# A hybrid encoder layer on one core: first layer norm from transposed blocks, all three with their root on 128x5 numbers, GpSimd out of them

## The chip, the cores and the metric

The kernel runs on one core of a Trainium2 chip. The metric is the device time of one execution in microseconds (us), lower is better. Before the change three runs took 3006.20, 3010.51 and 3011.99 us, so the median is 3010.51 us.

Names used below: TensorE is PE in the profile (PEld its weight loads), VectorE is DVE, ScalarE is ACT, GpSimd is POOL, and SyncE is SP. "q" behind an engine is its sequencer, which issues DMAs.

## The reference, cut to what matters

One layer of a chunk-streaming encoder is applied to 512 prompt tokens and 64 sample tokens, all of width 2048, in float32:

```
h  = LN0(x)
z  = h @ w_in                     # queries, keys, values of two kinds of attention, and a gate
h  = LN1(a*h + concat(oA, oB) @ w_o)
h  = LN2(a*h + relu(h @ w_up)^2 @ w_down)
h  = h + sigmoid(h @ w_pg + b_pg) * (p @ w_pe)

LN(v) = (v - mean(v)) * rsqrt(var(v) + 1e-5) * g + b      # over the 2048 features of a token
```

a is 2 to the power of 1/4. Attention A looks back 128 positions and has rotary positions and sinks, attention B looks back over everything with a forget gate; the sample tokens also read caches. Keys and values are outputs too.

## The kernel before, in words

**Layout.** All 576 tokens are handled together. Activations lie with features on partitions: `acc` holds 16 tiles of 128 features x 576 tokens. A product takes its weights 128 x 128 at a time and streams 288 tokens twice. For precision each float32 operand is split into a rounded part and a remainder (`x_hi`, `x_lo`; `w_hi`, `w_lo`), and `products` (L337 to L346) adds hi*hi, hi*lo and lo*hi, six matmuls of 128x288 in all.

**Weight stream.** SP fetches 394 units of 128x1024 weights in program order into a ring of four slots (L325 to L333). For each unit ACT rounds it to `w_hi` (`split`, L667) and DVE subtracts to get `w_lo` (`split`, L969). Each engine's program is written out by hand; `Ahead.upto(u)` says at which place of an engine's program the splits up to unit u are made. An engine runs its instructions strictly in that order.

**Order of the work.** LN0; a group of four output tiles worked on together (`quad`, L364: for each feature tile c it needs `x_lo` of c, and multiplies it into all four); attention A; attention B; `w_o`; LN1; a quad of `w_up`, then 16 blocks of up and down projections (a down block is 16 output tiles of 24 matmuls, two for each weight unit); the product `p @ w_pe`, which fills 16 tiles copied by ACT to `pe_out`; LN2; a quad and 12 tiles of `w_pg`; the stores.

**The three norms.** The mean is over partitions, which DVE can't sum over. All three go alike, in five steps:

1. *Shift.* PE multiplies feature tile 0 by a matrix of 1/2048 (`ln_shift`, L393); DVE takes 16 times that as `SH` (`ln_take_shift`, L975), a rough mean of each token.
2. *Centre and sum.* For each tile DVE subtracts `SH` (`ln_center`, L980, L981), ACT squares it into the single buffer `WK` (`ln_square`, L673, L676), DVE adds the square to `S2` (`ln_add`, L983, L987), and GpSimd adds the tile to `S1` (`ln_sum`, L1356, L1363). ACT may write `WK` again only when DVE has added the square before.
3. *Sums over partitions.* PE multiplies `S1` and `S2` by the 1/2048 matrix (`ln_sums`, L398, L403), which gives each token's mean and mean square on all 128 partitions, 576 tokens wide.
4. *Root.* `ln_finish` (L989) and ACT's `ln_root` (L678): DVE makes the variance in three passes over 128x576 numbers (L991 to L995), ACT takes exp(-0.5 ln) (L681, L683, with an activation table load before each), DVE makes one Newton step in three passes (L998 to L1002).
5. *Apply.* For each tile c the mean is subtracted and the result multiplied by the root (`ln_apply`, L1004, L1013); ACT scales and shifts (L697) and rounds to `x_hi` (L700), DVE makes `x_lo` (L1019). In LN0 and LN2 the subtraction is GpSimd's (L1370), in LN1 DVE's (L1009), and there GpSimd writes the residual a*h back to `acc` (L1374).

For LN0, steps 1 and 2 stand at the start of the program with nothing beside them. For LN1 they are spread over the `w_o` tiles, for LN2 over the last down block, where DVE's program has for every pair of tiles a `w_lo`, and for each tile `acc += tile` (`residual`, L1239, L1245), a centring of the tile before and an `S2` addition. Before the `w_o` tiles DVE also rebuilds h as `x_hi + x_lo` in a ring of three buffers (L1229), and GpSimd copies it to `acc` (L1519) once `acc` has been split as operand (L1223).

## Time and profile before

| what | value |
|---|---|
| runs shown | 3006.20, 3010.51, 3011.99 us (median 3010.51) |
| span of the profiled execution | 2998.6 us, from its first instruction to its last |
| TensorE, mean granted clock | 0.985 of full speed |
| PE busy | 2830.7 us, 94% of the span |
| DVE busy | 1283.9 us, 43% |
| ACT busy | 854.8 us, 29% |
| POOL busy | 310.6 us, 10% |
| DMA | 230.71 MB, mean 77 GB/s |

The page has no time of its own for the profiled execution beside its span. The three runs lie 7.6 to 13.4 us above it, which is what lies around the first and last instruction, and run to run differences.

How to read it: PE is busy nearly everywhere, so a time that is won on another engine counts only in a stretch in which PE stands still. The profile cuts the span into 40 slices of 75 us; PE's busy tenths are 1 in the first slice, and 8 or 9 nearly everywhere else.

### The profile page before, as it was taken

Reading aid. Unit: us, or ns where it says so; the run is one execution under the profiler, and the core shown is the slowest. Engines: PE = TensorE matmul, PEld = TensorE weight load, DVE = VectorE, ACT = ScalarE, POOL = GpSimd, SP = SyncE. Lnnn points to the kernel's source line nnn. Section 1 sums busy time; section 2 is a strip of 40 time slices with the busy share of each in tenths; the row PEclk is TensorE's granted clock in tenths of the full one; section 3 lists DMA queues with packets and bytes.
Section 4 is the critical chain, followed back from the end, with each engine's and each line's share of the span. In section 5 each row is a group of like instructions: output and inputs, shape, how many; then the busy total and the mean of one; then the engine's idle time right before and its main releaser. Section 6 shows DMA issues by size and latency. Waiting matters only on the chain.

```text
span 2998.6 us, 51516 instructions
## 1 busy us (share of the span) xinstructions
PE 2830.7 (94%) x20869; PEld 2751.4 (92%) x20869; DVE 1283.9 (43%) x1694; ACT 854.8 (29%) x1361; POOL 310.6 (10%) x305
## 2 busy tenths in 40 slices
PE   1889999999999979999999999999999999998898
PEld 0868899999889979999999999999999999998898
DVE  8654434334453384333333333333333333346732
ACT  3534434334332253112211211221122122214521
POOL 6210012112211140000000000000000000004200
PEclk8989999999999989999999999999999999999999
DMA  3201122222212222222222222222222222221231
GB/s 121 75 28 35 40 82 78 80 77 77 69 50 84 84 64 78 79 85 80 83 78 86 84 85 83 80 79 84 85 78 84 79 85 85 85 74 61 83 119 52
DMA packets 65270, 230.71 MB, mean 77 GB/s; under 512 B 9280, under 2 KB 10176, under 8 KB 64576
## 3 DMA queue, kind: packets, MB, share of 16 engines
q1 hardware_dynamic: 57312, 211.31, 22.0%
q0 software_dynamic: 6160, 15.41, 1.6%
q8 instruction: 160, 2.62, 0.4%
q10 hardware_dynamic: 1616, 1.18, 0.1%
q14 instruction: 22, 0.18, 0.0%
HBM read 217.71 MB, written 10.16 MB: 76 GB/s over the span
## 4 chain that ended last, share of the span: by engine, by line
PE 62%; DVE 2%; issue 1%; ACT 0%; POOL 0%; POOLq 0%; ACTq 0%; DVEq 0%
PE tile L342 60%; PE misc L342 1%; DVE acc L1013 0%; DVE x_lo L1019 0%; DVE w_lo L971 0%; DVE acc L1245 0%; DVE st L1000 0%; DVE st L1002 0%; DVE acc L1009 0%; ACT st L951 0%; DVE st L987 0%; DVE acc L981 0%; PE misc L403 0%; DVE st L998 0%; DVE st L1275 0%
## 5 line engine op out<-in xcount | busy, mean ns | idle before, releaser
L342 PE MATMUL tile<-x_hi,w_hi 128*128 128x288 f32 (+1 forms) x4000 | 885.3, 303 | 44.9 <-DVE x_lo L1019 22.2
L342 PE MATMUL tile<-x_lo,w_hi 128*128 128x288 f32 (+1 forms) x4000 | 859.5, 297 | 0.0
L342 PE MATMUL tile<-x_hi,w_lo 128*128 128x288 f32 (+1 forms) x4000 | 858.8, 296 | 0.0
L342 PEld LDWEIGHTS tile<-x_hi,w_hi 128*128 128x128 f32 (+1 forms) x4000 | 641.4, 189 | 74.4 <-issue 67.1
L342 PEld LDWEIGHTS tile<-x_lo,w_hi 128*128 128x128 f32 (+1 forms) x4000 | 645.5, 189 | 1.2
L342 PEld LDWEIGHTS tile<-x_hi,w_lo 128*128 128x128 f32 (+1 forms) x4000 | 645.1, 189 | 1.3
L665 ACT ACTIVATE w_hi<-w_raw 128x1024 fp32r<-128x1024 f32 x394 | 406.2, 1052 | 635.7 <-PE tile L342 617.6
L971 DVE TENSOR_TENSOR w_lo<-w_raw,w_hi 128x1024 fp32r<-128x1024 f32 x394 | 483.1, 1243 | 208.5 <-ACT w_hi L665 208.4
L342 PE MATMUL tile<-hid_hi,w_hi 128*128 128x288 f32 x2048 | 439.2, 296 | 3.9 <-DVE acc L1245 3.8
L342 PE MATMUL tile<-hid_lo,w_hi 128*128 128x288 f32 x2048 | 438.5, 296 | 0.0
L342 PE MATMUL tile<-hid_hi,w_lo 128*128 128x288 f32 x2048 | 438.3, 296 | 0.0
L1245 DVE TENSOR_TENSOR acc<-acc,tile 128x576 f32<-128x576 f32 x256 | 192.8, 753 | 418.1 <-PE tile L342 418.1
L342 PEld LDWEIGHTS tile<-hid_hi,w_hi 128*128 128x128 f32 x2048 | 330.0, 189 | 5.0 <-DVE w_lo L971 4.6
L342 PEld LDWEIGHTS tile<-hid_hi,w_lo 128*128 128x128 f32 x2048 | 330.0, 189 | 0.0
L342 PEld LDWEIGHTS tile<-hid_lo,w_hi 128*128 128x128 f32 x2048 | 330.0, 189 | 0.0
L1275 DVE TENSOR_TENSOR st<-st 128x576 f32<-128x576 f32 x64 | 48.5, 758 | 519.1 <-ACT st L900 518.8
L900 ACT ACTIVATE st<-tile 128x576 f32<-128x576 f32 x62 | 40.4, 652 | 566.5 <-PE tile L342 566.5
L1358 POOL MEMSET st<- 128x576 f32 x3 | 1.7, 581 | 1510.4 <-DVE hid_lo L1277 1509.8
L1028 DVE TENSOR_REDUCE stat<-misc 128x1 f32<-128x257 f32 (+7 forms) x160 | 73.7, 461 | 187.1 <-PE misc L429 107.0
L1363 POOL TENSOR_TENSOR st<-st,acc 128x576 f32<-128x576 f32 x48 | 82.8, 1725 | 265.4 <-DVE acc L981 265.1
L712 ACT ACTIVATE f_p<-misc,stat 128x128 f32<-128x128 f32 (+2 forms) x80 | 45.7, 572 | 173.1 <-DVE stat L1028 173.1
L1277 DVE TENSOR_TENSOR hid_lo<-st,hid_hi 128x576 fp32r<-128x576 f32 x64 | 48.5, 758 | 48.1 <-ACT hid_hi L665 48.1
(197 smaller groups left out, 2079.1 us busy)
## 6 DMA issues: line engine op xcount, KB each, us to landing
w_raw<-in_w SPq DMA_DIRECT2D x394, 512.0 KB, 3.6
acc<-in_x SPq DMA_DIRECT2D x4, 1152.0 KB, 9.4
out_y<-st POOLq DMA_DIRECT2D x16, 288.0 KB, 2.7
out_fox_v<-v_t POOLq DMA_DIRECT2D x8, 288.0 KB, 2.6
out_fox_k<-k_t POOLq DMA_DIRECT2D x8, 288.0 KB, 2.4
c_t<-in_ck POOLq DMA_DIRECT2D x8, 256.0 KB, 3.0
c_v<-in_cv POOLq DMA_DIRECT2D x8, 256.0 KB, 2.9
p_raw<-in_p POOLq DMA_DIRECT2D x1, 576.0 KB, 4.2
```

What stands on the lines that cost most here:

```text
L342: ins = nc.tensor.matmul(dst[:, h, :], w, x[:, h * HALF:(h + 1) * HALF], start=first and a == 0, stop=last and a == 2)
L665: return nc.scalar.activation(out, in_, func, scale=scale)
L712: nc.scalar.activation(p[:, j % 4, 0:width], scores_ps[:, at:at + width], ACT.Exp, bias=stat[:, s, 0:1], scale=1.0, accum_out=stat[:, s, 1 ...
L900: nc.scalar.activation(halves(WK), tile_ps(n), ACT.Relu).then_inc(tile_free[n % 2], 1)
L971: V.tensor_tensor(w_lo[:, u % RING, :], w_raw[:, u % RING, :], w_hi[:, u % RING, :], ALU.subtract)\
L1028: V.reduce_max(stat[:, j % 3, 0:1], scores_ps[:, at:at + width], AX, negate=True).then_inc(negmax, 1)
L1245: V.tensor_tensor(halves(d), halves(d), tile_ps(n), ALU.add).then_inc(tile_free[n % 2], 1)
L1275: V.tensor_tensor(WK2, WK, WK, ALU.mult).then_inc(hsq_done, 1)
L1277: V.tensor_tensor(hid_lo[:, m // 4 % 2, m % 4, :], WK2, hid_hi[:, m // 4 % 2, m % 4, :], ALU.subtract)\
L1358: P.memset(S1, 0.0).then_inc(ch_pool, 1)
L1363: P.tensor_tensor(S1, S1, feature_tile(src, i), ALU.add).then_inc(ln_s1, 1)
```

## The change

- **LN0's statistics** come another way. PE transposes `acc` in blocks: 4 groups of four feature tiles x 5 blocks of tokens, 80 transposes in all, four of which fill one PSUM bank with 128 tokens x 512 features (`ln_turn`). DVE reads each of these 20 banks with one BN_STATS and joins the results with five BN_AGGR (`ln_rows`), which gives mean and variance for each token, tokens on partitions, as 128x5 numbers. Steps 1 and 2 are gone for LN0; `acc` is no longer centred by `SH`.
- **LN1 and LN2, step 3:** the product is turned round. `S1` and `S2` are the weights, 128 tokens at a time, and one column of 1/2048 streams: 10 products of one column each. Step 2 stays, with the `S1` addition on DVE.
- **Step 4, all three:** the root is taken on 128x5 numbers: ACT's Sqrt (its table loaded by a dummy instruction ahead of the wait), DVE's reciprocal and a Newton step of three tiny instructions.
- **Spread:** ten products of a value repeated over 128 columns with the identity (`ln_broadcast`) write the mean and the root back to all partitions, 576 tokens wide; ACT copies the mean to `MU`, DVE the root to `RSTD`.
- **Step 5:** DVE subtracts the mean in all three norms; ACT writes a*h to `acc` in LN1.
- **GpSimd** has no part in the norms, and ACT makes the 16 copies of h before the `w_o` tiles.
- The transposes need the identity, so its load has a semaphore of its own.

The diff, cut to its core:

```diff
+            def ln_turn():
+                pe.wait_ge(ident_landed, 16)
+                for q in range(4):
+                    pe.wait_ge(x_landed[q], 16)
+                    for tt in range(5):
+                        i, n = 5 * q + tt, token_count(tt)
+                        if i >= 8:
+                            pe.wait_ge(st_taken, i - 7)
+                        for k in range(4):
+                            ins = nc.tensor.transpose(stat_bank(i)[0:n, 128 * k:128 * k + 128],
+                                                      acc[:, 4 * q + k, 128 * tt:128 * tt + n], ident_f[:, :])
+                        ins.then_inc(st_turned, 1)
...
             def ln_sums(L):
-                for k, s in enumerate((S1, S2)):
-                    for h in range(2):
-                        ins = nc.tensor.matmul(misc_halves(1024 * k)[:, h, :], mean_w[:, :], halves(s)[:, h, :],
+                for tt in range(5):
+                    n = token_count(tt)
+                    for k, s in enumerate((S1, S2)):
+                        ins = nc.tensor.matmul(misc[0:n, 2 * tt + k:2 * tt + k + 1], s[:, 128 * tt:128 * tt + n],
+                                               mean_w[:, 0:1], start=True, stop=True)
+                ins.then_inc(ln_summed, 1)
+
+            def ln_broadcast(L, eye):
+                pe.wait_ge(ln_rstd, L + 1)
+                for tt in range(5):
+                    n = token_count(tt)
+                    for at, v in ((0, mv[0:n, tt, 0:1]), (1024, lnv[0:n, 3, tt:tt + 1])):
+                        ins = nc.tensor.matmul(misc[:, at + 128 * tt:at + 128 * tt + n], v.to_broadcast([n, 128]), eye[0:n, 0:n],
                                                start=True, stop=True)
+                ins.then_inc(ln_spread, 1)
...
             def ln_root(L):
+                nc.scalar.activation(lnv[:, 5, :], lnv[:, 4, :], ACT.Sqrt)
                 act.wait_ge(ln_var, L + 1)
-                nc.scalar.activation(WK, VAR, ACT.Ln).then_inc(ln_log, 1)
-                act.wait_ge(ln_log, L + 1)
-                nc.scalar.activation(RSTD, WK, ACT.Exp, scale=-0.5).then_inc(ln_sd, 1)
+                nc.scalar.activation(lnv[:, 2, :], lnv[:, 1, :], ACT.Sqrt).then_inc(ln_sd, 1)
+
+            def ln_mean(L):
+                act.wait_ge(ln_spread, L + 1)
+                copy(MU, misc[:, 0:TOK]).then_inc(ln_mu, 1)
...
                     copy(x_hi[:, c, :], work).then_inc(x_hi_done, 1)
+                    if scaled:
+                        copy(acc[:, c, :], work, ALPHA).then_inc(ln_scaled, 1)
...
-            for c in range(KT):
-                ln_square(0, c, acc[:, c, :])
-            ahead.upto(1)
             act.wait_ge(consts, 16 * N_CONSTS)
+            act.wait_ge(ident_landed, 16)
             copy(ident_r[:, :], ident_f[:, :]).then_inc(masks, 1)
             copy(tri_r[:, :], tri_f[:, :]).then_inc(masks, 1)
             copy(win_r[:, :], win_f[:, :]).then_inc(masks, 1)
+            act.wait_ge(zeroed_v, 2)
             ln_root(0)
+            ahead.upto(1)
+            ln_mean(0)
             ln_apply(0, 0, acc, False, U_KV)
...
+            def residual_back(c):
+                act.wait_ge(y_sum, c + 1)
+                act.wait_ge(x_ready, 2 + KT + c + 1)
+                copy(acc[:, c, :], st[:, 2 + c % 3, :]).then_inc(y_ready, 1)
...
-                if n == T_PE + 8:
+                if n == T_PE + 7:
                     ln_root(2)
+            ln_mean(2)
...
-            def ln_add(c, i=None):
+            def ln_add(c, tile, i=None):
+                dve.wait_ge(ln_cent, lin(c + 1, i, 2))
+                dve.wait_ge(ln_s1, lin(c + 1, i, 2))
+                V.tensor_tensor(S1, S1, tile, ALU.add).then_inc(ln_s1, 1)
                 dve.wait_ge(ln_sq, lin(c + 1, i, 2))
                 dve.wait_ge(ln_s2, lin(c + 1, i, 2))
                 V.tensor_tensor(S2, S2, WK, ALU.add).then_inc(ln_s2, 1)
...
+            def ln_rows():
+                for q in range(4):
+                    for tt in range(5):
+                        i, n = 5 * q + tt, token_count(tt)
+                        dve.wait_ge(st_turned, i + 1)
+                        V.bn_stats(bst[0:n, tt, 6 * q:6 * q + 6], stat_bank(i)[0:n, :]).then_inc(st_taken, 1)
+                dve.wait_ge(st_taken, 20)
+                for tt in range(5):
+                    n = token_count(tt)
+                    chain.add(V.bn_aggr(mv[0:n, tt, :], bst[0:n, tt, :]))
```

**DVE at the start of the program.** Before (rows 3 to 8 of its order; `st` is the buffer of `S1`, `S2`, `SH`, `WK`, `misc` a PSUM tensor):

```order
L977 TENSOR_SCALAR st<-misc 128x576 [waits ch_dve,ln_mm,x_landed0]
L981 TENSOR_TENSOR acc<-acc,st 128x576 [waits x_landed0,ch_dve]
L981 TENSOR_TENSOR acc<-acc,st 128x576
L987 TENSOR_TENSOR st<-st 128x576 [waits ln_s2,ln_sq]
L981 TENSOR_TENSOR acc<-acc,st 128x576
L987 TENSOR_TENSOR st<-st 128x576 [waits ln_s2,ln_sq]
```

In the changed kernel, from the last banks of transposed tokens to the first product operand (`mv` holds means and variances, `lnv` the small numbers of the root):

```order
L1052 BN_STATS bst<-tile 64x6 [waits st_turned]
L1056 BN_AGGR mv<-bst 128x2 [waits st_taken]
L1056 BN_AGGR mv<-bst 128x2 x3
L1056 BN_AGGR mv<-bst 64x2
L1058 TENSOR_SCALAR lnv<-mv 128x5 [waits ch_dve]
L1073 RECIPROCAL lnv<-lnv 128x5 [waits ln_sd]
L1075 SCALAR_TENSOR_TENSOR lnv<-lnv 128x5 [waits ch_dve]
L1077 TENSOR_TENSOR lnv<-lnv 128x5 [waits ch_dve]
L1079 SCALAR_TENSOR_TENSOR lnv<-lnv 128x5 [waits ch_dve]
L1025 TENSOR_TENSOR w_lo<-w_raw,w_hi 128x1024 [waits w_hi_done] x2
L1083 COPY st<-misc 128x576 [waits ln_spread]
L1090 TENSOR_TENSOR acc<-acc,st 128x576 [waits ln_mu,ch_dve]
```

The 16 centrings and 16 additions over 128x576 numbers are gone, and the root's instructions have 5 numbers for each partition in place of 576. The first two `w_lo` now stand behind the root.

**DVE in the last down block, one pair of tiles.** Before:

```order
L971 TENSOR_TENSOR w_lo<-w_raw,w_hi 128x1024 [waits w_hi_done]
L1245 TENSOR_TENSOR acc<-acc,tile 128x576 [waits tile_done]
L981 TENSOR_TENSOR acc<-acc,st 128x576 [waits tile_free0]
L987 TENSOR_TENSOR st<-st 128x576 [waits ln_s2,ln_sq]
L1245 TENSOR_TENSOR acc<-acc,tile 128x576 [waits tile_done]
L981 TENSOR_TENSOR acc<-acc,st 128x576 [waits tile_free1]
L987 TENSOR_TENSOR st<-st 128x576 [waits ln_s2,ln_sq]
```

In the changed kernel:

```order
L1025 TENSOR_TENSOR w_lo<-w_raw,w_hi 128x1024 [waits w_hi_done]
L1321 TENSOR_TENSOR acc<-acc,tile 128x576 [waits tile_done]
L1035 TENSOR_TENSOR acc<-acc,st 128x576 [waits tile_free0]
L1041 TENSOR_TENSOR st<-st,acc 128x576 [waits ln_s1,ln_cent]
L1044 TENSOR_TENSOR st<-st 128x576 [waits ln_s2,ln_sq]
L1321 TENSOR_TENSOR acc<-acc,tile 128x576 [waits tile_done]
L1035 TENSOR_TENSOR acc<-acc,st 128x576 [waits tile_free1]
L1041 TENSOR_TENSOR st<-st,acc 128x576 [waits ln_s1,ln_cent]
L1044 TENSOR_TENSOR st<-st 128x576 [waits ln_s2,ln_sq]
```

Each pair has two instructions more on DVE, the `S1` additions that were GpSimd's. ACT's program for the pair is the same in both: one `w_hi` and two squares.

## Rows read from the trace of the kernel before

**Rows 1.** Waits of TensorE over the whole span: us in total, times, longest us

```profile
PE misc L403 <- DVE st L987: 48.6, 2, 41.8
```

**Rows 2.** Timeline of DVE in LN0: start us, us, instruction, count, idle before

```profile
45.91 1.95 DVE L981 TENSOR_TENSOR acc<-acc,st 128x576 f32<-128x576 f32 x1
47.79 0.74 DVE L987 TENSOR_TENSOR st<-st 128x576 f32<-128x576 f32 x1
...
89.09 0.74 DVE L1013 TENSOR_TENSOR acc<-acc,st 128x576 f32<-128x576 f32 x1
```

**Rows 3.** Timeline of TensorE and of GpSimd in LN0

```profile
50.55 3.83 PE L403 MATMUL misc<-st,mean_w 128*128 128x288 f32 x8 [41.83 <-DVE st L987]
71.85 0.82 PE L342 MATMUL misc<-x_hi,w_hi 128*128 128x288 f32 x2 [17.46 <-DVE x_lo L1019]
...
57.09 29.65 POOL L1370 TENSOR_TENSOR acc<-acc,st 128x576 f32 x16 [5.83 <-DVE st L995]
```

**Rows 4.** DMA issues of the first 100 us: size, median us to landing

```profile
ident_f<-in_ident ACTq DMA_DIRECT2D x1, 64.0 KB, 6.7
...
sv<-in_swa_cv ACTq DMA_DIRECT2D x1, 64.0 KB, 16.4
```

**Rows 5.** The line that loads x: duration in ns, first and last start, landing

```profile
L323 SPq DMA_DIRECT2D acc<-in_x x4: 389/425/586, 1.0 to 2.4; - x4
...
DMA to landing us min/median/max: 5.4/9.4/13.9
```

**Rows 6.** Timeline of ACT and its queue in LN0

```profile
1.18 0.40 ACTq L735 DMA_DIRECT2D ident_f<-in_ident  x1
...
7.16 2.83 ACTq L736 DMA_DIRECT2D sv<-in_swa_cv  x1
...
51.92 1.28 ACT L681 ACT_TABLE_LOAD   x1
```

**Rows 7.** Timeline of TensorE, two places with transposes behind one another

```profile
129.53 0.60 PE L500 MATMUL misc<-ident_r,va_t 128*128 128x128 f32 x4
...
155.55 0.67 PE L461 MATMUL misc<-ident_r,s_p 128*128 128x128 f32 x2
```

**Rows 8.** Busy time by stretch; PEclk is the last but two

```profile
150.00:156.00 6.00, 4.19 (x17) 3.37 (x17) 4.83 (x8) 2.43 (x7) 0.00 (x0) 0.50 0.00 0
```

**Rows 9.** Groups of DVE instructions by shape: busy us, mean ns

```profile
L1033 DVE RECIPROCAL stat<-stat 128x1 f32<-128x1 f32 x160 | 24.6, 154 | 0.9 <-ACT f_p L712 0.5
...
L1028 DVE TENSOR_REDUCE stat<-misc 128x1 f32<-128x512 f32 x16 | 11.1, 692 | 16.5 <-PE misc L429 16.4
...
L1116 DVE RECIPROCAL acc<-acc 16x576 f32<-16x576 f32 x1 | 3.7, 3732 | 0.0
```

**Rows 10.** Timeline of LN1, TensorE and DVE

```profile
1057.26 3.94 PE L403 MATMUL misc<-st,mean_w 128*128 128x288 f32 x8 [6.80 <-DVE st L987]
1074.91 0.82 PE L342 MATMUL tile<-x_hi,w_hi 128*128 128x288 f32 x2 [13.71 <-DVE x_lo L1019]
...
1068.69 0.76 DVE L1009 TENSOR_TENSOR acc<-acc,st 128x576 f32<-128x576 f32 x1
```

**Rows 11.** Timeline of DVE in the last down block, one pair of tiles

```profile
2725.61 1.23 DVE L971 TENSOR_TENSOR w_lo<-w_raw,w_hi 128x1024 fp32r<-128x1024 f32 x1 [1.76 <-ACT w_hi L665]
...
2728.75 0.74 DVE L1245 TENSOR_TENSOR acc<-acc,tile 128x576 f32<-128x576 f32 x1
2729.42 1.33 DVE L981 TENSOR_TENSOR acc<-acc,st 128x576 f32<-128x576 f32 x1
...
2733.17 1.23 DVE L971 TENSOR_TENSOR w_lo<-w_raw,w_hi 128x1024 fp32r<-128x1024 f32 x1 [1.76 <-ACT w_hi L665]
```

**Rows 12.** Timeline of TensorE behind the last down block

```profile
2743.83 0.85 PE L342 MATMUL tile<-p_hi,w_hi 128*128 128x288 f32 x2 [4.86 <-ACT pe_out L665]
...
2763.90 0.71 PE L342 MATMUL tile<-p_hi,w_hi 128*128 128x288 f32 x2 [2.07 <-ACT pe_out L665]
...
2780.63 0.82 PE L342 MATMUL tile<-x_hi,w_hi 128*128 128x288 f32 x2 [6.96 <-DVE x_lo L1019]
```

170 lines of the change are left out of this document (78 added, 92 removed).

## The prediction

> **What bounds the kernel now.** I read the busy shares first: PE 94%. So I looked for the places where PE stands still, in the list of what PE waited for, and then went through the timelines there, engine by engine. The largest wait is `ln_sums` on DVE's `S2` [rows 1], nearly all of it at the start of the program: PE stands 41.8 us before `ln_sums` and 17.5 us more before the first product of the first quad, which starts at 71.85 [rows 3]. So LN0 costs 72 us with nothing beside it. LN1 leaves PE 6.80 and 13.71 us idle [rows 10], LN2 is mostly covered by the last down block and the `pe_out` tiles, and leaves 4.86, 2.07 and 6.96 us [rows 12]. In each, the reader is to see who releases PE: DVE, directly or through ACT.
>
> One thing more stands in LN0's rows. A DVE subtraction with two operands in SBUF takes 1.95 us while GpSimd works, and 0.74 us once GpSimd's run of 16 subtractions has ended at 86.7 [rows 2, 3]. So GpSimd's help is not free: it makes DVE, which is the bound there, slower.
>
> **The change part by part.** The profiled span is 2998.6 us, and the runs' median is 11.9 us above it. I sum differences against the span and take the same 11.9 us around it.
>
> *LN0 up to the root.* Removed: everything up to 50.55. Added: transposes. They can start when x's first part and the identity have landed, 1.18 + 6.7 = 7.9 us [rows 4, 6]. No row shows 80 of them at once. Behind one another two took 0.67 us where the granted clock was 0.50, that is 1.2 GHz, [rows 7, 8], and four took 0.60 us where the clock was full; with the last one's own length taken off (about 0.45 and 0.27 us) that is 0.21 and 0.11 us each. PE has done nothing before this, so I take 0.21: 80 x 0.21 = 16.8 us, to 24.9 with the last one's tail. x's last part lands at the latest 2.4 + 13.9 = 16.3 us [rows 5], which is earlier than PE gets to it. BN_STATS is not in the trace. Nearest is the reduction of 128x512 numbers from PSUM, 0.69 us [rows 9]; 20 of them are 13.8 us, less than the transposes, so only the last counts: 25.6. With dearer instructions DVE would set the pace: a reciprocal costs 3732/576 = 6.5 ns for each number, 3.3 us for 512 [rows 9]. That is the upper end, and I take 0.69 because BN_STATS is a reduction. Five BN_AGGR and one small addition at some 0.15 us (the 128x1 reciprocal took 0.154 [rows 9]) give the variance at 26.6.
>
> ACT is not ready earlier. It now waits for all constants ahead of the root; the last was issued at 7.16 and lands 16.4 us later, at 23.6 [rows 4, 6]. Three copies of about 1.1 us together, a table load of 1.28 us [rows 6] and a dummy of 0.2 us follow: 26.2. So transposes and constants end within half a us of each other, and either may be late without help from the other. Sqrt to 26.9, four tiny DVE instructions at 0.19 us to 27.7.
>
> *Spread.* Ten float32 products are 20 instructions. Eight of 288 columns took 3.83 us at the start [rows 3], 0.48 us each; by columns 128 are 0.21 us. Lower bound 20 x 0.21 = 4.3 us; upper bound, if a weight load can't be hidden behind so few columns, the 0.48 us of the long ones, 9.6 us. I take 4.8, to 32.6; the next two `w_lo` of DVE and `w_hi` of ACT lie beside it. The two copies of 128x576, one on ACT, one on DVE, cost 0.8 us: 33.4.
>
> *Apply.* DVE does three subtractions and three multiplications, then `x_lo`. In LN1, which has this form already, 1068.69 to 1074.91 is 6.2 us [rows 10], of which GpSimd's writing of a*h makes three instructions half a us longer; without it 5.3. The quad starts at 38.7 instead of 71.85: **-33.1 us**. Inside it PE needs 3.2 us for each c (24 matmuls at 0.133), DVE 2.7 us (2.0 us of x work and half a `w_lo`) now that nothing slows it, so the 1.4 us that PE waits there before also go: **-1.4 us**.
>
> *Before the `w_o` tiles.* GpSimd's 16 copies go to ACT, 0.68 us each. ACT has gaps of more than that beside each tile, and PE sets the pace; DVE's extra memset stands in front of the first: **+0.5 us**, bounds -0.5 and +3.
>
> *LN1.* The `S1` additions lie in the 12.8 us that PE needs for a tile. At the end DVE has two more, but loses the slow centring, so `ln_sums` starts as before. From 1057.26: twenty loads of weights for one column each, for which the eight long instructions' 3.94 us [rows 10] are the nearest price, 4.5; small copies and variance 1.0; Sqrt 0.3; Newton 0.8; spread 4.0; copies 0.9; apply 5.3. That is 16.8 against 17.65 before: **-0.9 us**. The three wide passes on either side of the root, and the second table load, were worth 8 us; turning the numbers round costs nearly all of that. Bounds -4 and +4.
>
> *LN2, last down block.* Here DVE and ACT are in a loop that PE waits for. A pair of tiles takes 2733.17 - 2725.61 = 7.56 us [rows 11] where PE's 48 matmuls need 6.4. The loop: last `S2` addition, square on ACT, then ACT's `w_hi`, then DVE's `w_lo`. ACT can't take `w_hi` earlier, since it stands behind the square in its program, so DVE is idle for 1.76 us in every pair. GpSimd leaving takes 0.58 us off one centring (1.33, others 0.75) and about 0.1 elsewhere; the two `S1` additions cost 0.67 each, the distance of two starts in [rows 11]. Net +0.7 for each pair, six pairs, and +0.2 at the tail: **+4.4 us**. This work was hidden on GpSimd, and its cover is gone.
>
> *LN2, behind it.* From 2743.83 to the quad at 2780.63 it is 36.8 us [rows 12]. The 2.07 us wait in it goes, because ACT no longer has two wide functions and two table loads between two `pe_out` copies. What is left: 14 tiles of 12 matmuls at 0.133, 22.4, and 1.5 for the low clock at their start; sums 2.4; spread 2.7; behind the last tile a copy, the copy of the mean and 5.3 of apply, 6.6 against 6.96. Together 35.6: **-1.2 us**. In the quad DVE is fast at once, and the next gap goes: **-1.6 us**.
>
> Sum: -33.1 - 1.4 + 0.5 - 0.9 + 4.4 - 1.2 - 1.6 = -33.3 us, span 2965.3, time **2977 us**.
>
> Two rules of the Trainium skill speak on single terms. The Trainium skill, "TensorE: Matmul & The Clock Gate", section "Part 4: PE-mode transpose", says that transposes don't bring up the clock as other work does. The sum already takes the low level; the other way is a rival below. The Trainium skill, "ScalarE: Activation LUTs", section "What ACT_TABLE_LOAD costs", gives 1283 ns for the load, which the trace shows too, and a drain of 1380 ns beside it, which no row of mine shows apart: by that page of the Trainium skill the first quad would start about 1 us later, and the time be 2978.
>
> **The rivals.**
>
> *Transposes bring the clock up.* For it: the clock has only two levels, and PE would be at work for 17 us on end. Against: no row has a run of transposes that raised it; in [rows 7, 8] they ran at 0.50 between other work. That is also where the rule of the Trainium skill above points. The transposes would then cost 9 us, DVE's 20 reductions would set the pace, and the constants (26.2) would become the bound; the spread would cost 2.5 instead of 4.8. Worth 0.4 + 2.3: 2974 us.
>
> *Small products are dear.* If every one of the small float32 instructions costs the long ones' 0.48 us, LN0's spread gets 4.8 us longer, LN1's sums and spread 10.7, and LN2's, at the full clock and so at half that price each, 4.5: 2977 + 20 = 2997 us.
>
> *The loop isn't longer.* If the `S1` additions fit into the 1.76 us that DVE is idle, the 4.4 us don't come: 2973 us. Against: that idle time is a wait for ACT, which waits for DVE's last instruction.
>
> *BN_STATS as dear as a reciprocal* (the slower side). With 3.3 us each, DVE ends at 8.1 + 66 = 74 instead of 25.6: +48.5 us, 3026 us. It decides from 2.5 us each, where 20 x 2.5 = 50 us is the sum of the forecast's gain of 33 us and its 17 us of transposes. Against: reductions from PSUM run at 1.35 ns for a number.
>
> *The change doesn't do what it says:* if DVE's 1.95 us had another cause than GpSimd, it would stay. The quad would go at 6.9 us for each c instead of 3.2, and LN2's with it: above 3040 us. Against: the fall to 0.74 us falls together with GpSimd's end.
>
> **How the numbers follow.** Forecast 0.50; clock comes up 0.22; small products dear 0.09; loop not longer 0.14; BN_STATS dear, or DVE slow as before, 0.03; anything else 0.02. The forecast's own bounds, the 0.21 or 0.48 us of a product, the copies before `w_o` and LN1, are -6 and +8. The range reaches from the loop case's and the clock case's lower bounds to half way into the case of dear products: 2967 to 2989. Less than 0.2% (6 us, twice the spread of the runs shown) can't be told from no change. All cases but the last give at least 17 us: faster 0.96, same 0.02, slower 0.02.
>
> **What would show it.** Right: the first product of the first quad at 37 to 41 us; the last BN_STATS at 25 to 26, each about 0.6 to 0.7 us, with DVE idle between them; DVE's two-operand instructions at 0.75 us everywhere in the norms; pairs of the last down block 8.2 to 8.3 us apart; PE idle before LN1's quad about 13 us less the small products. Wrong: BN_STATS behind one another without gaps and the end later than 28 us (DVE sets the pace); the spread longer than 6 us; pairs still 7.5 us apart; waits of PE on the last attention pair longer than before; or a norm's end that waits for ACT's constants.

## The result, and the profile after

The changed kernel takes 2955.05 us (median of four runs, 2954.74 to 2956.46) against 3008.36 for the kernel before (four runs, 3005.99 to 3011.99): ratio 0.9826, 95% interval 0.9814 to 0.9838, 53.3 us less. The forecast was 2977 (2967 to 2989): the sign was right, the gain was 22 us too small, and the result lies below the range.

The page of the changed kernel, span and busy time:

```profile
span 2954.9 us, 51431 instructions
PE 2835.8 (96%) x21021; PEld 2760.4 (93%) x21021; DVE 1244.1 (42%) x1759; ACT 856.9 (29%) x1377; POOL 120.6 (4%) x190
```

This profiled execution took 2956.46 us, so 1.6 us lie around its span. The spans differ by 43.7 us, not by 53.3; where the rest is follows below. The same places in both traces give this table (the moment is the start of an instruction, and the last column is what was gained or lost since the place above):

| up to | before | after | difference | in this part | forecast |
|---|---|---|---|---|---|
| first product of LN0's quad | 71.85 | 38.07 | -33.8 | -33.8 | -33.1 |
| `w_lo` of unit 72, before `w_o` | 819.80 | 784.80 | -35.0 | -1.2 | -1.4 |
| `w_lo` of unit 102, in the `w_o` tiles | 1041.76 | 1007.39 | -34.4 | +0.6 | +0.5 |
| first product of LN1's quad | 1074.91 | 1038.81 | -36.1 | -1.7 | -0.9 |
| `w_lo` of unit 120, ahead of the MLP loop | 1185.15 | 1151.08 | -34.1 | +2.0 | 0 |
| `w_lo` of unit 348, last down block | 2652.23 | 2604.27 | -48.0 | **-13.9** | 0 |
| first product of p behind that block | 2743.83 | 2700.38 | -43.5 | +4.5 | +4.4 |
| first product of LN2's quad | 2780.63 | 2738.17 | -42.5 | +1.0 | -1.2 |
| last `w_lo` | 2968.46 | 2924.74 | -43.7 | -1.3 | -1.6 |

The norms came out nearly as worked out. What was not foreseen stands in the MLP loop, which the change doesn't touch.

One trace on each side settles the large terms but not those of about 1 us. The stretch from LN0's quad to `w_o` took 799 us here, and 797.5 to 801.0 in the eleven traces below that have the changed norms and nothing added to LN0 on TensorE.

**LN0 after.** Timeline of TensorE and VectorE in the changed kernel (start us, us, instruction, count, idle before):

```profile
8.12 3.68 PE L415 MATMUL tile<-ident_f,acc 128*128 128x128 f32 x16 [8.12 <-DMA ident_f<-in_ident]
...
17.34 1.91 PE L415 MATMUL tile<-ident_f,acc 128*128 128x128 f32 x16
27.16 0.77 PE L441 MATMUL misc<-ident_f,mv 128*128 128x128 f32 x2 [7.90 <-DVE lnv L1079]
...
38.07 0.82 PE L354 MATMUL misc<-x_hi,w_hi 128*128 128x288 f32 x2 [6.12 <-DVE x_lo L1098]
```

```profile
19.87 2.46 DVE L1052 BATCH_NORM_STATS2 bst<-tile 128x6 f32<-128x512 f32 x4
22.37 0.74 DVE L1056 BATCH_NORM_AGGREGATE mv<-bst 128x2 f32<-128x24 f32 x5
23.15 0.17 DVE L1058 TENSOR_SCALAR lnv<-mv 128x5 f32<-128x5 f32 x1
26.22 0.19 DVE L1073 RECIPROCAL lnv<-lnv 128x5 f32<-128x5 f32 x1 [2.90 <-ACT lnv L722]
...
31.99 0.76 DVE L1083 COPY st<-misc 128x576 f32<-128x576 f32 x1 [2.46 <-PE misc L441]
32.78 0.76 DVE L1090 TENSOR_TENSOR acc<-acc,st 128x576 f32<-128x576 f32 x1
```

The first 16 transposes take 0.22 us each, the last 16 0.11: the clock came up while they ran. From then on VectorE's BN_STATS (BATCH_NORM_STATS2 in the profile) set the pace, 0.60 us from start to start, and end at 22.3. The variance is there at 23.3, and VectorE then stands for 2.90 us, because ScalarE is late. Subtractions take 0.76 us at once, where they took 1.95 in [rows 2]. Timeline of ScalarE:

```profile
23.76 0.31 ACT L705 ACTIVATE ident_r<-ident_f 128x128 fp32r<-128x128 f32 x1 [12.18 <-DMA sv<-in_swa_cv]
...
24.59 1.28 ACT L720 ACT_TABLE_LOAD   x1
25.89 0.21 ACT L720 ACTIVATE lnv<-lnv 128x5 f32<-128x5 f32 x1
26.00 0.19 ACT L722 ACTIVATE lnv<-lnv 128x5 f32<-128x5 f32 x1
```

It waits for the last constant, copies the masks, loads the table, and only then takes the root that VectorE has wanted since 23.3.

**The last down block after**, timeline of VectorE over one pair of tiles:

```profile
2681.18 1.23 DVE L1025 TENSOR_TENSOR w_lo<-w_raw,w_hi 128x1024 fp32r<-128x1024 f32 x1 [1.76 <-ACT w_hi L705]
...
2682.99 0.75 DVE L1035 TENSOR_TENSOR acc<-acc,st 128x576 f32<-128x576 f32 x1
2683.65 0.75 DVE L1041 TENSOR_TENSOR st<-st,acc 128x576 f32<-128x576 f32 x1
...
2689.50 1.23 DVE L1025 TENSOR_TENSOR w_lo<-w_raw,w_hi 128x1024 fp32r<-128x1024 f32 x1 [1.76 <-ACT w_hi L705]
```

The pair takes 8.32 us instead of 7.56 [rows 11], and the 1.76 us of waiting for ScalarE are unchanged.

**The MLP loop after.** Timeline of TensorE at the first down part of the loop, the up part behind it, and the next down part; each part is 384 matmuls. Before:

```profile
1181.81 0.42 PE L342 MATMUL tile<-hid_hi,w_hi 128*128 128x288 f32 x2
...
1233.01 0.42 PE L342 MATMUL tile<-x_hi,w_hi 128*128 128x288 f32 x2
...
1284.21 0.42 PE L342 MATMUL tile<-hid_hi,w_hi 128*128 128x288 f32 x2
```

After:

```profile
1147.74 0.43 PE L354 MATMUL tile<-hid_hi,w_hi 128*128 128x288 f32 x2
...
1198.51 0.42 PE L354 MATMUL tile<-x_hi,w_hi 128*128 128x288 f32 x2
...
1248.43 0.42 PE L354 MATMUL tile<-hid_hi,w_hi 128*128 128x288 f32 x2
```

Before, both parts take 51.20 us, 133.3 ns for each matmul. After, the down part takes 50.77 (132.2 ns) and the up part behind it 49.92 (130.0 ns). The first up part of every round, behind the loop's branch, stays at 133.3. TensorE waits for no other engine in either kernel here; only at the branch it stands for 1.2 to 2.0 us in each round, in both.

### The profile page after: what moved, and what is told of

It is laid out like the page before. It is cut to its first block, busy times and chain, and to the rows that moved or that the text cites. A ratio compares the mean times of both kernels' runs of the same rounds, so it can differ in the third digit from the quotient of the medians.

```text
span 2954.9 us, 51431 instructions
## 1 busy us (share of the span) xinstructions
PE 2835.8 (96%) x21021; PEld 2760.4 (93%) x21021; DVE 1244.1 (42%) x1759; ACT 856.9 (29%) x1377; POOL 120.6 (4%) x190
## 4 chain that ended last, share of the span: by engine, by line
PE 92%; DVE 3%; issue 2%; ACT 2%; DMA 1%; ACTq 0%; DVEq 0%; POOL 0%; POOLq 0%
PE tile L354 81%; PE misc L519 3%; PE misc L354 3%; PE misc L499 1%; PE misc L463 1%; PE misc L462 1%; ACT w_hi L705 1%; DMA sv<-in_swa_cv 1%; DVE stat L1107 0%; PE misc L441 0%; PE tile L553 0%; PE misc L502 0%; PE misc L467 0%; DVE st L1041 0%; DVE acc L1035 0%
## 5 line engine op out<-in xcount | busy, mean ns | idle before, releaser
L1025 DVE TENSOR_TENSOR w_lo<-w_raw,w_hi 128x1024 fp32r<-128x1024 f32 x394 | 474.7, 1222 | 214.7 <-ACT w_hi L705 214.6
L1574 POOL DMA_DIRECT2D out_y<-st x16 | 8.6, 541 | 1868.0 <-DVE st L1418 1855.0
L754 ACT ACTIVATE s_p<-misc,stat 128x129 f32<-128x129 f32 (+2 forms) x80 | 35.5, 443 | 110.4 <-DVE stat L1107 110.4
```

The lines of the kernel that those rows point to most:

```text
L754: nc.scalar.activation(p[:, j % 4, 0:width], scores_ps[:, at:at + width], ACT.Exp, bias=stat[:, s, 0:1], scale=1.0, accum_out=stat[:, s, 1 ...
L1025: V.tensor_tensor(w_lo[:, u % RING, :], w_raw[:, u % RING, :], w_hi[:, u % RING, :], ALU.subtract)\
```

## The experiments

The times below are medians of four or five runs, or one run where it says so. The median of before in the five sessions lay between 3003.79 and 3006.92 us.

The changed kernel itself ran only in the first session, where before took 3008.36. A difference from its 2955.05 us therefore holds to some 2 to 5 us, and what is smaller rests on the traces. Set against before in their own session, a_consts, a_s1pool, a_warm and a_x64 (ratios 0.9818 to 0.9833) can't be told from the changed kernel (0.9826); a_addr (0.9874), a_early (0.9787) and the combined versions (0.9757 to 0.9775) can.

### Is it the buffers' addresses, or the program's place?

The change adds two small buffers ahead of `st`, which move `st`, the hidden operands and all later buffers by 192 bytes in each partition, and it lengthens TensorE's program ahead of the loop.

**b_addr**, the kernel before with the shift alone:

```diff
+        sb("spare", [128, 48])
         st = sb("st", [128, 5, TOK])
```

> The kernel before with one unused buffer of 48 floats per partition ahead of the buffer `st`, so that `st`, the hidden operands and all later buffers lie 192 bytes further on, where the changed kernel has them. Nothing else differs. Theory A (the MLP loop is faster after the change because its buffers have moved): the matmuls of the loop fall from 133.3 ns apart to 132.2 in the down parts and 130.0 in the second up part, and the run is 13 to 15 us shorter than before, with LN0 and the norms unchanged. Theory B (position of the program's instructions): 133.3 ns everywhere, no difference over 3 us. Theory C (the clock, the temperature of the chip or the run itself): cadence and time differ from run to run without regard to this edit.

2991.29 us against 3006.92, ratio 0.9949 (0.9933 to 0.9966): 15.6 us for a buffer that nobody uses. The trace has 132.2 ns in the down parts and 130.0 in the second up parts.

**b_ops**, the kernel before with a longer program:

```diff
+            for _ in range(60):
+                nc.tensor.matmul(misc[:, 1920:1921], mean_w[:, :], mean_w[:, 0:1], start=True, stop=True)
             ln_shift(acc[:, 0, :])
```

> The kernel before with 60 extra float32 products of one column at the start of TensorE's program (120 instruction pairs, as many as the changed kernel has more of ahead of the MLP loop), into a part of PSUM that nobody reads, in the time in which TensorE waits for VectorE anyway. Buffers lie as before. Theory A (buffer addresses): 133.3 ns in the whole MLP loop, time within 3 us of before. Theory B (the loop body's place in TensorE's instruction stream): 132.2 and 130.0 ns as in the changed kernel, 13 to 15 us shorter. The clock: if small products alone bring it up, it stands at full in this stretch; the first quad stays at about 72 us either way.

133.3 ns in the whole loop: theory B falls. The time is 3032.37 us, 25 more, and this part of the expectation was wrong by my own doing: the products stand ahead of `ln_shift`, whose result VectorE waits for, so they were not in idle time. They show something else. Timeline of TensorE:

```profile
6.78 25.76 PE L507 MATMUL misc<-mean_w 128*128 128x1 f32 x120 [6.78 <-DMA acc<-in_x]
32.40 2.27 PE L395 MATMUL misc<-acc,mean_w 128*128 128x288 f32 x4
```

120 instructions of one column start 0.214 us apart, from the first to the last, and the wide ones behind them about 0.5 us, as in [rows 3]: 26 us of one-column products did not bring the clock up, where transposes did within some 5 us. (The clock column reads 1.00 in this stretch of both kernels; the durations say otherwise, so ahead of its first change it is no evidence.)

**a_addr**, the changed kernel at the addresses of before (`mv` and `lnv` allocated behind all other buffers):

> The changed kernel with its two small buffers (`mv`, `lnv`) moved behind all others, so that `st` and every later buffer lie at the addresses they have before the change. Instructions are the same. Theory A: the MLP loop goes back to 133.3 ns, and the run is 13 to 15 us longer than the changed kernel, 2968 to 2971 us, which is a gain of some 39 us over before. Theory B: 132.2 and 130.0 ns as in the changed kernel, 2955 us.

2968.61 us, 13.6 more than the changed kernel; 133.3 ns throughout. So 14 us of the change's gain come from 192 bytes, and the change itself is worth 38 us here (3006.92 to 2968.61, ratio 0.9874, 0.9856 to 0.9891).

### Which buffer, and which property of its address?

All runs here start from a_addr or from the changed kernel, and all but a_kick differ from it only in unused bytes, such as these:

```diff
+        sb("spare", [128, N], f32, mlp)
         hid_hi = sb("hid_hi", [128, 2, 4, TOK], f32r, mlp)
```

**a_hid**, only the hidden operands moved, by 192 bytes (one run):

> The kernel with the changed program at the addresses of before (mv and lnv behind all buffers), with 192 unused bytes per partition ahead of the two hidden operands `hid_hi` and `hid_lo`, so that only these two lie where the changed kernel has them; `st` and the rest stay at before's addresses. Read from the distance of matmuls in the MLP loop. If TensorE's reads of the hidden operands are what depends on the address: 132.2 ns in the down parts. If it is the address of `st`, into which ScalarE and VectorE write beside it: 133.3 in the down parts. The second up part (130.0 in the changed kernel) reads x, which has never moved, while the other engines write the hidden operands and `st`: 130.0 says it is their write addresses, 133.3 says `st`. Time: 2955 or 2968 us, between if only one of the two follows.

2953.21 us, 132.2 and 130.0 ns. The hidden operands alone decide; `st` has no part. The x operand's 130.0 comes with them, though x has not moved.

**a_hid128** and **a_hid64**, the same by 128 and by 64 bytes (one run each):

> As the run that moved only the hidden operands (all other buffers at before's addresses), but by 128 bytes instead of 192, so that they begin at a multiple of 256 bytes. Before the change they begin 128 bytes behind such a multiple, in the changed kernel 64 behind it; a half of 288 numbers is 1152 bytes, 4.5 times 256, so the halves read in turn begin at 0 and 128 in the one case, at 64 and 192 in the other. Theory (what counts is the place within 128 bytes): 133.3 ns in the whole MLP loop, about 2968 us. Rival (any other distance to the rest will do, and 128 bytes is as good): 132.2 and 130.0 ns, 2953 us.

> Only the hidden operands moved from before's addresses, now by 64 bytes (moved by 192: 132.2 and 130.0 ns; by 128: 133.3). The place within 128 bytes is that of the move by 192, the place within 256 is not. If 128 bytes are the period: 132.2 in the down parts, 130.0 in the second up parts, about 2954 us. If it is 256: 133.3, or a third value.

128 bytes: 2968.36 us, and the timeline of TensorE has both parts at 133.3 ns (51.18 us):

```profile
1147.35 0.43 PE L359 MATMUL tile<-hid_hi,w_hi 128*128 128x288 f32 x2
...
1198.53 0.43 PE L359 MATMUL tile<-x_hi,w_hi 128*128 128x288 f32 x2
...
1249.71 0.43 PE L359 MATMUL tile<-hid_hi,w_hi 128*128 128x288 f32 x2
```

64 bytes: 132.2 ns in all down parts, so 64 and 192 are alike, 0 and 128 are alike, and the period is 128 bytes. But 2962.28 us, not 2954: only three of the seven second up parts ran at 130.0, the other four at 133.3, which is 5.1 us of the 9 between this trace and that of a_hid. Another 3 are two falls of the clock in the loop, 3.4 us at half each. The gain of the down parts is sure, that of the up parts is not.

**a_x64**, x's two operands moved by 64 bytes in the changed kernel:

```diff
+        sb("spare_a", [128, 16])
         x_hi = sb("x_hi", [128, KT, TOK], f32r)
         x_lo = sb("x_lo", [128, KT, TOK], f32r)
+        sb("spare_b", [128, 48])
```

> The changed kernel with 16 unused floats ahead of `x_hi` and 48 behind `x_lo`: the two operands made of x begin 64 bytes further on, so that their place within 128 bytes is that of the hidden operands in the changed kernel; everything behind them moves by 256 bytes and keeps its place within 256. Theory (place within 128 bytes of the operand that streams): the products that read x fall from 133.3 to about 130 ns too; about 9000 of them are at 133.3 in the changed kernel, so up to 30 us shorter, less where TensorE waits for others; with the products of the hidden operands (132.2, perhaps 130.0 then) 25 to 40 us, 2915 to 2930 us. Rival (the hidden operands' distance to x or the weights counts, not their own place): x products unchanged at 133.3 ns, time 2955 or, if the hidden ones fall back to 133.3, 2968 us.

2951.14 us, 4 less than the changed kernel, and far from 2915 to 2930. All products are now at 132.2 ns: the first up parts and the tiles of `w_o` and `w_pg` won 1.1 ns, the second up parts lost their 130.0. The rule of the place within 128 bytes holds for x too, but what it gives is 132.2, not 130.0.

**a_kick** (one run) puts six products of a hidden operand behind the loop's branch. **a_x64h** exchanges the roles of x and hidden:

> The changed kernel with six products ahead of the first up part of every round of the MLP loop, which read a hidden operand (64 bytes off a multiple of 128) and write PSUM that nobody reads. In the changed kernel the products of x run at 130.0 ns in the up part that follows a down part directly, and at 133.3 in the up part behind the loop's branch. Theory (the pattern of 130.0 is entered by going from an operand at 64 to one at 0 within 128 bytes, and lost at a pause): first up parts at 130.0 ns too, 1.3 us less for each of 7 rounds and 0.8 for the six products: 2 to 4 us shorter. Rival (it takes a whole down part, or the branch is not what loses it): 133.3 as before, 5.5 us longer.

> x's operands at 64 within 128 bytes as in the run that moved x, but the hidden operands back at 0: the changed kernel's arrangement with the roles exchanged. Theory (an operand at 64 runs at 132.2; one at 0 runs at 133.3, but at 130.0 where it follows one at 64 without a pause): up parts and the products of w_o and w_pg 132.2, all sixteen down parts 130.0, since each follows an up part directly. Against both at 64 (2951 us) that is 2.2 ns for 6144 products, 13.5 us: 2936 to 2940 us. Rival (the 130.0 belongs to x's products, or to writes beside them): down parts 133.3, 2957 us.

Both expectations fell, and the rivals came. With a_kick the first up parts stay at 133.3 (2961.42 us). With a_x64h 14 of the 16 down parts ran at 133.3 and two at 130.0 (2957.74 us), though each follows an operand at 64. The same addresses in a_best2 (below) gave 130.0 in two of 16 as well. So at full clock an operand at 64 within 128 bytes runs at 132.2 ns in every trace here. One at 0 runs in one of two patterns: mostly 133.3, where every fourth matmul starts 140 ns after the one before and the others 131, or 130.0, where 128 or 129 and 132 or 131 take turns. The second I saw only in a part that follows one with an operand at 64, and not always there. The branch doesn't rule it out: in a_sums (below) one up part behind it ran at 130.2, and the second up part of that round at 133.3. What chooses is open.

### The norms' own terms

**a_consts**, the root of LN0 ahead of ScalarE's wait for the constants:

```diff
+            act.wait_ge(zeroed_v, 2)
+            ln_root(0)
             act.wait_ge(consts, 16 * N_CONSTS)
...
-            act.wait_ge(zeroed_v, 2)
-            ln_root(0)
             ahead.upto(1)
```

> The changed kernel with ScalarE's dummy Sqrt (its table load) and the Sqrt of LN0's root ahead of the wait for the constants and of the three mask copies. In the changed kernel VectorE's variance is there at 23.3 us and ScalarE's Sqrt starts at 26.0, since the last constant lands at 23.7 and copies and a table load follow. If the constants bound LN0's end: Sqrt at 23.5, first quad at 35.3 to 35.9 instead of 38.07, 2.3 to 2.8 us shorter. Rival: something else ends later (the two first splits of the weights, or the spread waits for the masks' copies on ScalarE ahead of its copy of the mean): less than 1 us.

The reciprocal starts at 24.00 instead of 26.22, the quad at 35.85, and from there to the end of the trace the kernel is 2.0 us ahead. So the constants were the bound, as I had expected. The runs show only 0.5 us (2954.52 us), from another session, and the profiled execution of the changed kernel was the longest of its four: this size hangs on two traces.

**a_early**, `w_hi` one place earlier in ScalarE's program of the last down block:

```diff
-                ahead.upto(U_MLP + 248 + n // 2 + 2)
+                ahead.upto(U_MLP + 248 + (n + 1) // 2 + 2)
                 if n >= 1:
                     ln_square(2, n - 1, acc[:, n - 1, :])
```

> The changed kernel with ScalarE's `w_hi` of the last down block one place earlier in its program, ahead of the square of the pair's first tile instead of behind the square of its second. My theory (a loop of VectorE's last S2 addition, square, w_hi, w_lo): VectorE's 1.76 us of idle time in each pair go, the pair takes what VectorE is busy for, 8.33 - 1.76 = 6.6 us, TensorE's waits of about 2 us a pair nearly vanish, 9 to 12 us shorter than the changed kernel, 2943 to 2946 us. Rival (VectorE waits there for something else, or the ring slot comes free too late): pairs stay above 8 us, less than 2 us gained.

2939.62 us, 15.4 less than the changed kernel; 13.5 between the traces, where I had expected at most 12. Of these, 12.5 are there at the first product of p, and 1.0 comes behind it. Timeline of VectorE, two `w_lo` in turn:

```profile
2658.53 1.22 DVE L1025 TENSOR_TENSOR w_lo<-w_raw,w_hi 128x1024 fp32r<-128x1024 f32 x1
...
2665.02 1.21 DVE L1025 TENSOR_TENSOR w_lo<-w_raw,w_hi 128x1024 fp32r<-128x1024 f32 x1
```

6.49 us a pair, no wait ahead of `w_lo`: the loop over ScalarE was what TensorE waited for, and it is gone.

**a_s1pool**, LN2's `S1` additions back on GpSimd:

> The changed kernel with LN2's sixteen S1 additions back on GpSimd, as before the change; nothing else. My theory (the two S1 additions lengthen the pair by 0.67 each, GpSimd beside VectorE costs 0.6 to 0.7 back): pair 7.5 to 7.6 us instead of 8.33, one centring in two at 1.33 us instead of 0.75, 4 to 5 us shorter than the changed kernel. Rival (GpSimd's absence gave nothing there, the pair would be shorter still): 7.0 us a pair, 8 us shorter. Rival (the pair is not set by VectorE): pair stays at 8.3, no difference.

2949.17 us, 5.9 less, and 7.5 between the traces. Timeline of VectorE:

```profile
2675.91 1.23 DVE L1025 TENSOR_TENSOR w_lo<-w_raw,w_hi 128x1024 fp32r<-128x1024 f32 x1 [1.76 <-ACT w_hi L705]
...
2679.72 1.34 DVE L1035 TENSOR_TENSOR acc<-acc,st 128x576 f32<-128x576 f32 x1
...
2683.48 1.23 DVE L1025 TENSOR_TENSOR w_lo<-w_raw,w_hi 128x1024 fp32r<-128x1024 f32 x1 [1.76 <-ACT w_hi L705]
```

7.57 us a pair, and one centring at 1.34 instead of 0.75: both the price of the additions and what GpSimd's presence costs are as forecast. In this one place the change is a loss. The Trainium skill, "SBUF — State Buffer", section "Who interferes with whom", says that a VectorE instruction with two inputs in SBUF contends with a GpSimd instruction that reads SBUF; the trace agrees, 1.34 us here and 1.95 in [rows 2]. The `acc += tile` ahead of it here, with one input in PSUM, runs beside the same GpSimd addition and keeps its 0.75 us.

**a_sums** (one run), two transposes between the pairs of LN2's one-column sums:

```diff
+                    if L == 2 and tt < 4:
+                        keep_busy(2, stat_bank(7))
```

> The changed kernel with two transposes that nobody reads behind each pair of LN2's one-column sums but the last. In the changed kernel the granted clock falls to half for 3.3 us some 2 us behind these sums (2.16 us of one-column products between long ones), though TensorE never stands still there, and the products take 0.24 us each instead of 0.133. Theory (to the clock, one-column products look like idleness): with transposes between them the clock stays at 1.00, the sums take 3.0 us instead of 2.2, and from the first product of p to LN2's spread it is 0.8 to 1 us less than now (22.1 us). Rival (the clock falls for another reason): half clock in the same place, 0.9 us more than now.

Busy time by stretch, the changed kernel and then a_sums (PEclk is the last but two). Both stretches have TensorE at work without a pause:

```profile
2716.00:2719.30 3.30, 3.30 (x16) 3.30 (x15) 1.49 (x3) 1.08 (x2) 0.00 (x0) 0.50 0.08 10
```

```profile
2716.00:2719.30 3.30, 3.30 (x27) 3.30 (x26) 1.23 (x2) 1.43 (x4) 0.00 (x0) 1.00 0.22 40
```

The fall to half clock is gone. From the sums to the spread it is 9.34 us (2711.32 to 2720.66) instead of 10.07 (2712.41 to 2722.48), 0.8 us of filler included. From the first product of p to the spread it is 20.5 instead of 22.1, but 0.9 of that lies ahead of the sums, where both kernels are the same.

But the transposes are not shown to be the cause. The 15 traces that have LN2's one-column sums without filler show the fall in twelve, 10.1 us from sums to spread, and not in three (a_hid, a_hid64, a_x64), 8.6 us. In a_hid the sums end at 2713.4, and the stretch at the same distance behind them reads:

```profile
2715.00:2718.30 3.30, 3.30 (x27) 3.30 (x26) 1.42 (x3) 1.61 (x3) 0.00 (x0) 1.00 0.16 35
```

So the fall costs 1.5 us where it comes. With the transposes it is missing in both traces that have them (a_sums and a_combo2). That fits the theory, but two cases don't show it. b_ops above is the firm evidence on one-column products: they don't bring the clock up.

**a_warm**, filler transposes in TensorE's idle time:

```diff
+            def keep_busy(count, bank, eye=ident):
+                for _ in range(count):
+                    nc.tensor.transpose(bank[:, 384:512], mean_w[:, :], eye[:, :])
...
+            keep_busy(60, stat_bank(7), ident_f)
             ln_broadcast(0, ident_f)
+            keep_busy(56, stat_bank(0), ident_f)
...
+            keep_busy(40, stat_bank(7))
             ln_sums(1)
+            keep_busy(36, stat_bank(7))
             ln_broadcast(1, ident)
+            keep_busy(52, stat_bank(0))
```

> The changed kernel with transposes that nobody reads in TensorE's idle times of LN0 (60 behind the last real ones, 56 behind the spread) and LN1 (40, 36 and 52 ahead of the sums, ahead of the spread and behind it), each group shorter at 0.11 us each than the idle time that it fills. If transposes keep the granted clock up as they brought it up in LN0: clock 1.00 throughout, LN0's spread 2.5 us instead of 4.8 and the first products of its quad 0.133 us each at once, LN1's ten sums 2.1 instead of 4.1, its spread 2.5 instead of 4.8, its quad at full clock; together 4 to 5 us in LN0 and 5 to 7 in LN1, 2943 to 2946 us. Rival (transposes don't hold the clock): half clock where it was, and the filler itself, at 0.22 us each, is longer than the idle time: 10 to 25 us longer.

2948.55 us, 6.5 less. In the trace the clock stays up through LN0, the quad starts at 35.83 and runs at full pace at once: 4.6 us are won at its end, in the expected range, and 6.4 at `w_lo` of unit 72. LN1 gave 0.6. Timeline of TensorE in LN1:

```profile
1015.17 3.44 PE L435 MATMUL misc<-mean_w,st 128*128 128x1 f32 x20 [2.27 <-DVE st L1054]
1018.54 6.15 PE L421 MATMUL misc<-ident_r,mean_w 128*128 128x128 f32 x36
```

The clock fell 0.7 us into the one-column sums, behind 2.27 us of idleness. The filler behind them took 0.17 us each instead of 0.11, and it stood ahead of the spread.

### Put together

> The changed kernel with three edits together: the Sqrt of LN0 ahead of the constants, w_hi earlier in the last down block, and filler transposes in LN0 and LN1, those of LN1 rearranged: 54 ahead of the sums, two behind each pair of one-column sums, 30 ahead of the spread, 50 behind it. In the run with the first fillers, LN1 gained only 0.6 us: the clock fell to half in the 2.3 us of idle time and 3.4 us of one-column products behind the first group, and the 36 transposes, at half clock, took 6.15 us and held up the spread. If that is right: clock 1.00 through LN1, sums, spread and quad 5 to 6 us shorter; the three edits add to 2.0 + 13.5 + 6 (LN0) + 5 = 23 to 27 us, less 1 or 2 where Sqrt and filler win the same time: 2929 to 2933 us. Rival (one-column products let the clock fall whatever stands between): LN1 gains nothing, 2935 us.

**a_combo** joins a_consts, a_early and the fillers: **2932.11 us**, ratio to before 0.9762 (0.9744 to 0.9779), 23 us less than the changed kernel; the clock is at 1.00 through LN1's sums and spread and into its quad. LN1 itself gave less than expected, 1.8 us at its quad, since I had taken the gap between sums and spread for 4.7 us: TensorE waits 1.77 us there, and the rest of the 5.84 are the sums themselves. **a_combo2** mends that (8 transposes there, and those between LN2's sums):

> The combined version (2932.1 us) with 8 instead of 30 filler transposes ahead of LN1's spread and with the transposes between LN2's sums. In the combined version the filler of 3.5 us stood in a gap of 1.8 us and so held up the spread; with 8 (0.9 us) LN1's quad starts 1.5 to 2.5 us earlier, LN2 gives 0.8 to 1 us: 2928 to 2930 us. Rival (the variance's chain was as late as the filler): LN1 unchanged, 2931 us.

LN1's quad starts 1.7 us earlier, sums to spread in LN2 is 9.33 us, both as expected; yet 2932.66 us, the same. Its trace lost 2.6 us against a_combo inside the MLP loop, with all parts at the same 132.2, 130.0 and 133.3 ns. Of this, 1.5 are a fall of the clock, 3.4 us at half from 1493.4, behind the 1.9 us pause at a branch; the rest are longer pauses at the branches. Why a pause is longer in one execution than in another is open. **a_best** and **a_best2** add the addresses of a_x64 and a_x64h to a_combo:

> All edits of the combined version and the 64 bytes ahead of `x_hi`. If the two gains add: the combined version's time less 25 to 40 us, 2892 to 2908 us. If x's place does not count, within 3 us of the combined version.

> The combined version (2932 us) with the addresses of the run before. If the theory holds the gains add, since TensorE sets the pace in the MLP loop: 2932 less 14 to 18 us, 2914 to 2918 us. If the down parts are at 133.3: 2935 to 2939 us.

2932.99 and 2936.60 us: nothing to be had from x's address. In a_best the second up part of each round loses 0.86 us and the first wins 0.40. The two also show that the filler doesn't always hold the clock: with LN1's filler as in a_combo, it fell to half 2.2 and 2.4 us behind the start of LN1's sums, for 6.8 us in a_best and 3.4 in a_best2, and sums to quad took 18.2 and 16.5 us instead of 15.0.

## Why the prediction was right and wrong

**"I take the same 11.9 us around it" was wrong, and made the forecast 10 us too long.** I had one profile and three runs of before, and took the distance of the median to the span for something that every execution has. Every run since shows its own span: 1.6 us below its time, in both kernels. The profiled execution of before was simply a quick one; runs of before lie between 3000.24 and 3011.99 us. So the forecast by my own terms should have been 2965.3 + 1.6 = 2967, and the gain 33 us against a median 8 us above the profile's execution. The trace of b_addr, with the norms of before, shows where such a difference lies: outside the loop and its last block it is 6.3 us longer than that of before, 3.2 of it between LN0's quad and `w_o` and 2.0 behind LN1.

**What the sum left out: 13.9 us in the MLP loop.** The prediction had no term for code whose instructions don't change. b_addr and a_addr show that the moved buffers make it, and a_hid, a_hid64 and a_hid128 that it is the place of the hidden operands within 128 bytes. 15 down parts at 0.43 us each are 6.4 us, 7 up parts at 1.28 us 9.0 us; about 1.5 us is given back, most of it in longer pauses at the branch. Nothing in the trace of before could have priced it, but that buffers move could have been read from the diff.

Both together are 24 us, and the miss is 22. The other terms came out 3.5 us longer than forecast in sum, and the profiled execution of the changed kernel took 1.4 us more than its median.

*LN0* (-33.1, came -33.8). The end at 38.7 was 38.07, by a path that differs in its steps. One of the prediction's own signs of being wrong is there, an end that waits for ACT's constants, and half of another: BN_STATS stand behind one another without gaps, but end at 22.3 and not later than 28. That the number held is in part luck: the variance came 3.3 us earlier than forecast (23.3 for 26.6), and the constants' 26.2, which had stood beside it unused, took its place. Transposes did bring up the clock, so they ended at 19.2 and not 24.9, and VectorE's BN_STATS (0.67 us, forecast 0.69) set the pace, as my rival had it. It was worth 0.6 us and not 2.7, because the constants were the bound in both cases, and the clock fell again (at 22.9) in the 7.9 us of waiting that follow, so the spread took 4.8 us as forecast. The Trainium skill, "TensorE: Matmul & The Clock Gate", section "Part 4: PE-mode transpose", says that transposes don't bring the clock up; the trace says they do (0.22, then 0.11 us each), and a_warm, where they keep it up through LN0. Of the extra drain that the Trainium skill, "ScalarE: Activation LUTs", section "What ACT_TABLE_LOAD costs", gives beside a table load, the trace shows nothing: the copy before ends at 24.58, the load starts at 24.59 and takes 1.28 us, and the next instruction starts at 25.89.

*Inside the quad, and before `w_o`* (-1.4 and +0.5, came -1.2 and +0.6): the numbers fit, but they are smaller than what that stretch varies by from trace to trace.

*LN1* (-0.9, came -1.7): sums to quad took the 16.8 us that were worked out, with two errors that cancel (sums to spread 5.8 for 6.6, the spread 4.8 for 4.0, at half clock); the rest is that the sums start 0.9 us earlier. Just behind stands a term that I did not have, +2.0 us. The clock is at half for the quad's first 4.7 us instead of 3.0, and it falls once more at 1094.7. The same row is in b_addr, whose norms are those of before. Busy time by stretch, the changed kernel and then b_addr:

```profile
1094.00:1098.00 4.00, 2.85 (x12) 2.85 (x13) 2.53 (x4) 2.24 (x4) 0.00 (x0) 0.58 0.00 0
```

```profile
1134.70:1138.20 3.50, 2.92 (x12) 2.92 (x13) 2.54 (x4) 1.68 (x3) 0.00 (x0) 0.52 0.00 0
```

From LN1's quad to the first down part the changed kernel and b_addr both take 108.9 us, but before takes 106.9 and a_addr, with the changed norms, 107.0. So the new norms are not what costs these 2.0 us; what makes the clock fall in one trace and not in another is open.

*The last down block* (+4.4, came +4.5): right, and a_s1pool and a_early show each half of the reasoning, the price of two additions and the loop over ScalarE. The rival "the loop isn't longer" falls.

*Behind it* (-1.2, came +1.0). The 2.07 us wait did go, and the sums took 2.2 us for the 2.4 forecast. The term that was mis-sized is "1.5 for the low clock"; the trace has about 4 us of it. The first products of p run at half clock for 5.4 us instead of 3.2, so that first product to sums takes 12.0 us instead of 11.1; and behind the sums come 3.3 us more at half, worth 1.5. Both vary from trace to trace with the same instructions: a_addr, a_early and a_s1pool have 11.0 to 11.2 us to the sums, and a_hid has no fall behind them.

*Small products*: 0.21 us at half clock and 0.11 at full, for 128 columns and for one (LN2's 20 take 2.16 us). The rival of 0.48 us falls. *BN_STATS as dear as a reciprocal*: falls.

*The chances.* "All cases but the last give at least 17 us" doesn't follow from the rivals: dear small products give 2997 us, a gain of 13.5, and dear BN_STATS 3026, a loss. And 6 us is once the spread of the runs shown (5.8), not twice.

## What to carry to other kernels

Compare a span with the time of the same execution only; the distance of a profile to the median of other runs is scatter, not overhead. When a diff adds or resizes a buffer, look at the start-to-start distance of matmuls in code that it doesn't touch: moving one operand by 192 bytes was worth 14 us here. Where an engine's idle time is constant in every round (1.76 us), look in the releaser's program for work that could stand one place earlier, before taking work off the waiting engine.

## What the runs showed of the hardware

- The distance of matmuls of 288 float32 columns hangs on the place of the streamed operand within 128 bytes (0 and 64 were tried): 132.2 ns at 64; at 0 mostly 133.3, with one start in four 140 ns behind the last, and at times 130.0.
- Transposes of 128 columns bring TensorE's clock up (0.213 to 0.109 us each, in every trace that has them at the start) and held it through LN0 in all five runs with filler; in LN1 they held it in a_combo and a_combo2, and not in a_best and a_best2.
- One-column products don't bring the clock up: 26 us of them at the start stayed at 0.214 us each. Behind 2.2 us of them in a busy stretch 3.4 us at half clock followed in twelve of 15 traces; that they are the cause is not shown.
- BN_STATS of 128x512 numbers from PSUM takes 0.67 to 0.70 us, 0.60 from start to start; an aggregate of 24 numbers 0.12 to 0.18 from start to start.
